# The last third of a hybrid decoder trunk: stage joins taken out, norms set between products, residual rows loaded earlier, sample rows in column halves

## The chip, the cores and the metric

The kernel runs on all 8 cores of one Trainium2 chip. A time is the device time, in microseconds (us), of the slowest core. TensorE is PE in the profile (its weight loads PEld), VectorE DVE, ScalarE ACT, GpSimd POOL (it issues the weight loads here), SyncE SP (it issues all other transfers).

## The reference

One trunk layer for prompts and samples that share weights, cut to the part that the change touches:

```python
    mixed = jax.nn.sigmoid(gate_a) * y_a + jax.nn.sigmoid(gate_b) * y_b
    x = x + mixed @ w_out
    hf = rmsnorm(x, g_norm2)
    x = x + jnp.square(jax.nn.relu(hf @ w_ff1)) @ w_ff2
    return x, s_gla_new.astype(s_gla.dtype), s_conv_new.astype(s_conv.dtype)
...
    y_prompt = rmsnorm(hp, g_final)
    y_sample = rmsnorm(hs, g_final)
```

Ahead of it stand a norm, the input projection, gated linear attention with its state, and a depthwise convolution of width 31. The model width is 2048, the MLP's 8192.

## The kernel before

Each core has 1088 rows: 1024 prompt rows in 8 blocks of 128, and 64 sample rows as a ninth block. Matrices are bf16 on TensorE with sums in float32. Each engine runs a program written by hand, in the order of the code; `Tally` objects are semaphores with planned values, and `Banks` plans which PSUM bank a group of products writes and who must have read it before (`free`). Five banks go round for products, two more (`tbank`) for transposes. `group` records every matmul of a plain group, so nearly all products carry its line, L645.

Weights come through two slots of 2 MB in bf16 (`wslot`, 16 x 512 per partition), filled in turn by POOL (L1883, converting from float32 on the way). POOL waits until the last group that reads a slot's old content (`last_group`) is done. So a load has the length of one stage of products to arrive.

The stages around the change, with their functions (`pe_mix`, `pe_mlp`, `act_mlp`, `dve_mlp`, `sp_program`):

1. The mixing: gates `gb` and the second product `pw`, four times each, in `pe_mix`. DVE writes the mixed rows, transposed, to `mixT` (L1823, L1825). `hT` (the normed input) is last read by `gb`, `oT` by the stage before.
2. Join 6. A `barrier` drains an engine and makes it wait until four engines have come.
3. Output projection: for each of 4 column groups `cg` of 512 and each of 9 row blocks, 16 matmuls (128 x 512 moving columns); DVE adds each result to the residual rows `x1` (named `x` in the profile; L1835). SP loads the residual rows, 8 x 1 MB and 0.5 MB, and the gain at the start of this stage, as `x1` lies where `hT` and `oT` were.
4. Join 7, then the norm: ACT squares and sums a block and makes its inverse root (`act_rms_stat`, L1096 to L1100), DVE multiplies by root and gain (L1457), PE turns the block with 16 transposes (L678), DVE and ACT copy the result to `hfT` (L1469, L1121).
5. MLP, 8 passes `g` over 1024 of its columns: `f1`, 8 x 3 groups of 16 matmuls (512, 512 and 64 moving columns), with ACT copying (L1441) and DVE squaring the positive part to `fT` (L1847); then `f2` in two halves, each 9 row blocks x 4 column groups x 4 matmuls, added to `x1` by DVE (L1860). In `f2` and in the output projection a row block is the stationary side, so the ninth, of 64 rows, uses 64 of the array's 128 columns, and streams as many moving columns (512) as a full one.
6. Join 8, then for 9 blocks the final norm: ACT as above, DVE's product with the gain to `yo` (L1869), SP's store (L1988).

The convolution, earlier in the program, has matmuls that use 32 array columns each, in turn on the four quarters of the columns (L972):

```python
                            ins = e.matmul(bk[32 * j:32 * j + 32, :], lhsT=lhsT, rhs=u4[cc % 2][:, j, c0:c0 + 512],
                                           start=(k == 0), stop=(k == 7))
```

The program begins with a norm whose transposes already stand between groups of products (`pe_block`, L688).

## Time and profile before

| | us |
|---|---|
| median of 3 runs (3110.79 to 3116.47) | 3111.11 |
| the profiled execution | 3110.44 |
| span of its slowest core, core 5, first to last instruction | 3108.6 |
| from join 6 to the first output product of column group 1 | 48.1 |
| the rest of the output projection | 96.0 |
| from its end to the first MLP product | 45.3 |
| MLP, 8 passes | 974.2 |
| from its end to the end of the span | 33.6 |

The profile is of one execution. PE's busy time counts the stretches in which a matmul was under way; a matmul lasts longer than the distance to the next one, so the distances, not the durations, give its price. A clock of 1.00 in a stretch means that TensorE was granted its full clock throughout.

### The profile page before, as it was taken

To read this page: it belongs to the slowest core of one execution; us is meant where nothing else is said; L and a number is where in the kernel's file an instruction comes from. 1 tells how busy PE (TensorE), PEld (TensorE's weight loads), DVE (VectorE), ACT (ScalarE), POOL (GpSimd) and SP (SyncE) were. 2 spreads that over 40 slices of the span, in tenths; PEclk is the share of its full clock that TensorE was granted. 3 is DMA by queue.
4 is the path that set the end of the run, shared out by engine and by line. 5 is a ranking of instruction groups with operands and counts; after the bars stand their busy time and mean duration, and the time that the engine had idled before them with its cause. 6 is when DMAs were issued, how large, how long until landed. Compare 5 with 4: busy or idle time off the path is not lost.

```text
span 3108.6 us, 46241 instructions; the slowest of 8 cores (3077.2 to 3108.6 us)
## 1 busy us (share of the span) xinstructions
PE 2803.8 (90%) x17092; PEld 1323.9 (43%) x17092; DVE 1129.9 (36%) x1871; ACT 738.6 (24%) x1393; POOL 158.1 (5%) x159
## 2 busy tenths in 40 slices
PE   2899998989986799978899999869999999999995
PEld 1344443434332355534344444334444444444442
DVE  2442152433424122203310222143553643644637
ACT  2441344434353111115431000041001001010012
POOL 0000010111111000000000000000000000000000
PEclk8999999999976899999999999979999999999998
DMA  9159156564564577753333445533343534435353
GB/s 217 28 127 150 21 156 144 134 162 112 157 121 149 133 143 142 142 118 55 55 55 59 77 80 133 107 54 55 55 81 61 77 65 72 69 68 82 55 82 129
DMA packets 225719, 309.50 MB, mean 100 GB/s; under 512 B 10864, under 2 KB 170096, under 8 KB 220673
## 3 DMA queue, kind: packets, MB, share of 16 engines
q0 software_dynamic: 163248, 163.65, 35.5%
q1 hardware_dynamic: 62255, 142.91, 15.1%
q8 instruction: 143, 2.34, 0.3%
q14 instruction: 73, 0.60, 0.1%
HBM read 398.62 MB, written 48.74 MB: 144 GB/s over the span
## 4 chain that ended last, share of the span: by engine, by line
PE 80%; DMA 10%; ACT 4%; issue 3%; DVE 2%; SPq 1%; DVEq 0%; ACTq 0%; POOL 0%; POOLq 0%
PE bank L645 62%; PE tbank L789 3%; PE bank L789 3%; DMA sg_s<-S 3%; DMA S<-sg_in 3%; PE bank L810 2%; PE tbank L810 2%; PE bank L972 2%; DMA wslot<-w_out 2%; DMA walr<-w_in 1%; PE bankOS L876 1%; ACT S0b L1303 1%; DMA wslot<-w_in 1%; ACT f_junk L1096 1%; PE bank L1004 0%
## 5 line engine op out<-in xcount | busy, mean ns | idle before, releaser
L645 PE MATMUL bank<-wslot,fT 128*128 128x512 bf16 (+1 forms) x2304 | 501.3, 379 | 0.0
L645 PE MATMUL bank<-hfT,wslot 128*128 128x512 bf16 (+1 forms) x3072 | 474.7, 318 | 0.8 <-ACT hfT L1121 0.8
L645 PE MATMUL bank<-hT,wslot 128*128 128x512 bf16 (+1 forms) x2560 | 470.8, 345 | 2.5 <-SPq L1993 2.5
L1860 DVE TENSOR_TENSOR x<-bank,x 128x512 f32<-128x512 f32 (+1 forms) x576 | 397.0, 691 | 100.4 <-DVE x L1860 71.1
L645 PEld LDWEIGHTS bank<-wslot,fT 128*128 128x128 bf16 (+1 forms) x2304 | 226.1, 99 | 271.6 <-issue 10.1
L645 PEld LDWEIGHTS bank<-hfT,wslot 128*128 128x128 bf16 x3072 | 230.9, 98 | 246.6 <-issue 5.7
L645 PEld LDWEIGHTS bank<-hT,wslot 128*128 128x128 bf16 x2560 | 218.2, 99 | 243.6 <-issue 11.6
L1441 ACT ACTIVATE xs<-bank 128x512 f32<-128x512 f32 (+1 forms) x192 | 83.9, 471 | 828.5 <-PE bank L645 828.4
L1847 DVE SCALAR_TENSOR_TENSOR fT<-bank,xs 128x512 bf16<-128x512 f32 (+1 forms) x192 | 97.0, 533 | 382.5 <-ACT xs L1441 382.5
L789 PE MATMUL bank<-wslot,hT 128*128 128x512 bf16 (+1 forms) x576 | 147.9, 391 | 0.9 <-DMA wslot<-w_in 0.9
L789 PE MATMUL tbank<-wslot,hT 128*128 128x512 bf16 (+1 forms) x576 | 148.3, 393 | 0.0
L645 PE MATMUL bank<-wslot,mixT 128*128 128x512 bf16 (+1 forms) x576 | 127.4, 383 | 16.7 <-DMA wslot<-w_out 14.7
L1696 DVE SCALAR_TENSOR_TENSOR S<-S,decS,bank 128x512 f32<-128x512 f32 x128 | 94.8, 746 | 90.0 <-PE bank L645 85.9
L645 PE MATMUL bank<-oT,wslot 128*128 128x512 bf16 (+1 forms) x768 | 118.9, 317 | 0.5 <-ACT mixT L1389 0.5
L645 PE MATMUL bank<-cb,wslot 128*128 128x512 bf16 (+1 forms) x768 | 118.6, 317 | 0.0
L1883 POOL DMA_DIRECT2D wslot<-w_in x46 | 52.9, 1153 | 1119.1 <-PE bank L645 491.3
L876 PE MATMUL bankOS<-S0b,QmT 128*64 128x512 bf16 x128 | 46.6, 451 | 67.0 <-ACT S0b L1303 67.0
L645 PEld LDWEIGHTS bank<-wslot,mixT 128*128 128x128 bf16 (+1 forms) x576 | 57.0, 100 | 86.8 <-issue 22.6
L1823 DVE TENSOR_TENSOR m<-bank,sgb 128x512 f32<-128x512 f32 (+1 forms) x48 | 25.6, 534 | 183.1 <-PE bank L645 183.1
L1303 ACT ACTIVATE S0b<-S 128x1024 bf16<-128x1024 f32 x64 | 67.4, 1053 | 77.3 <-DMA S<-sg_in 72.5
L645 PEld LDWEIGHTS bank<-oT,wslot 128*128 128x128 bf16 x768 | 58.0, 98 | 61.1 <-issue 0.7
L645 PEld LDWEIGHTS bank<-cb,wslot 128*128 128x128 bf16 x768 | 57.8, 98 | 60.4
(217 smaller groups left out, 2566.0 us busy)
## 6 DMA issues: line engine op xcount, KB each, us to landing
wslot<-w_ff POOLq DMA_DIRECT2D x32, 2048.0 KB, 15.4
wslot<-w_in POOLq DMA_DIRECT2D x22, 2048.0 KB, 19.6
S<-sg_in SPq DMA_DIRECT2D x64, 512.0 KB, 4.1
sg_s<-S SPq DMA_DIRECT2D x64, 512.0 KB, 3.2
u<-ub SPq DMA_DIRECT2D x256, 100.0 KB, 6.1
wslot<-w_in POOLq DMA_DIRECT2D x24, 1024.0 KB, 16.4
p_x<-x_pre SPq DMA_DIRECT2D x8, 1024.0 KB, 21.9
m_x<-x_main SPq DMA_DIRECT2D x8, 1024.0 KB, 11.0
```

The source lines that it names most:

```text
L645: ins = e.matmul(out, lhsT=l, rhs=r, start=(i == 0), stop=(i == n - 1))
L789: ins = e.matmul(fbank[B.of[key]][0:T, :], lhsT=hT[:, kc, tb * 128:tb * 128 + T], rhs=ws[:, kc, :], start=(kc == 0), stop=(kc == 15))
L810: ins = e.matmul(fbank[B.of[key]][:, 0:n], lhsT=ws[:, kc, c * 128:(c + 1) * 128], rhs=hT[:, kc, c0:c0 + n], start=(kc == 0), stop=(kc == 15))
L876: ins = e.matmul(bankOS[0:64, :], lhsT=QmT[:, dc, s, :], rhs=S0b[s % 2][:, dc, :], start=False, stop=(s == 15 and dc == 1))
L972: ins = e.matmul(bk[32 * j:32 * j + 32, :], lhsT=lhsT, rhs=u4[cc % 2][:, j, c0:c0 + 512], start=(k == 0), stop=(k == 7))
L1096: e.activation(out=junk[0:T, :], in_=x[0:T, :], func=AF.Square, accum_out=s[0:T, 0:1]).then_inc(ss_a.sem, 1)
L1303: e.activation(out=S0b[s % 2], in_=S0[s % 2], func=AF.Copy).then_inc(s0_bf.sem, 1)
L1441: e.activation(out=xs[i % 2][:, 0:n], in_=pbank[B.of[key]][:, 0:n], func=AF.Copy).then_inc(xs_ok.sem, 1)
L1696: e.scalar_tensor_tensor(out=S0[s % 2][:, dc, :], in0=S0[s % 2][:, dc, :], scalar=decS[:, dc * 16 + s:dc * 16 + s + 1], in1=pbank[B.of[key ...
L1847: e.scalar_tensor_tensor(out=fT[:, j, c0:c0 + n], in0=pbank[B.of[key]][:, 0:n], scalar=0.0, in1=xs[i % 2][:, 0:n], op0=ALU.max, op1=ALU.mu ...
L1860: e.tensor_tensor(out=x1[tb][0:T, cg * 512:(cg + 1) * 512], in0=pbank[B.of[key]][0:T, :], in1=x1[tb][0:T, cg * 512:(cg + 1) * 512], op=ALU ...
L1883: e.dma_start(out=dst, in_=src).then_inc(ld_w[slot_of[key]].sem, 16)
```

## The change

From the output projection on: joins 6, 7 and 8 go; engines wait for single results instead. The row blocks are taken in the order 4 to 7, 0 to 3, and the residual rows of blocks 4 to 7 are loaded at join 5 (when `oT` is free), those of 0 to 3 when the last `gb` product is done (`hT` free), sample rows and gains after the last `pw` product. ACT's sums, DVE's product with the gain, PE's transposes and their copies stand, block by block, between the products of the last column group and of the first `f1` pass, in an order written out by hand (`F_SEQ`, `TURN_OUT`, `TURN_F1`). The first `f1` pass begins with the second 512 rows. The 64 sample rows are kept as a tile of 128 partitions x 1024 (`x1p`), upper half of partitions for column groups 0 and 2, lower for 1 and 3; their products go in pairs (`side_by_side`), one on array columns 0 to 63, one on 64 to 127, with the same stationary rows and two moving column groups. A small product with a 0/1 matrix (`pair_sum`) adds the two halves' sums of squares. In the last pass both halves of `f2` are one group of 8 matmuls, sample rows first; the extra weights have a place of their own (`whome`), loaded during the first pass. The final norm of a block and its store stand between the products of later blocks, and the result is written in place.

```diff
@@ module
+OUT_TB = (4, 5, 6, 7, 0, 1, 2, 3)
+F_SEQ = (4, 8, 5, 6, 7, 0, 1, 2, 3)
+F1_FIRST = ([(j, t) for t in (1, 0, 2) for j in range(4)] + [(j, t) for j in range(4, 8) for t in (1, 0, 2)])
+F1_REST = [(j, t) for j in range(8) for t in range(3)]
+F1_ALL = [(g, j, t) for g in range(8) for j, t in (F1_REST if g else F1_FIRST)]
+TURN_OUT = {7: (4,), 0: (5,), 1: (8, 6), 2: (7,), 3: (0,)}
+TURN_F1 = {0: 1, 1: 2, 2: 3}
...
@@ build_program: tensors
+    x1 = several("x1_", R1, 4, (D,), F32) + several("x1_2", R2, 4, (D,), F32)
+    x1p = at("x1p", R3, (1024,), F32)
...
+    whome = at("whome", R3 + 4096, (16, 512), BF16)
...
@@ build_program: loads, last_group
+            if (g, half) != (7, 1):
+                loads.append((("f2", g, half), [(w_ff2_v[:, k0:k0 + 4, :], -1, 0)]))
...
+        if kind == "out":
+            return (kind, i, OUT_TB[-1]) if i % 2 else ("outp", i // 2)
...
@@ pe_mix, pe_mlp
-        barrier(e, 6)
+        def turn(b):
+            e.wait_ge(*h_ok.at(("f", b)))
+            src = f_h[F_SEQ.index(b) % 2]
+            for g in range(1 if b == 8 else 2):
+                key = ("fT", b, g)
+                free(e, key)
+                for j in range(8):
+                    ins = e.transpose(out=pbank[B.of[key]][:, j * 128:(j + 1) * 128],
+                                      in_=src[:, (8 * g + j) * 128:(8 * g + j + 1) * 128], identity=ident_b)
+                ins.then_inc(mm.sem, 1)
+
+        def pair_sum(k, i):
+            e.wait_ge(*ss_a.at((k, 8, "sum")))
+            key = ("pair", k)
+            free(e, key)
+            group(e, key, pbank[B.of[key]][:, 0:2], [(pair, pss[i])])
+
+        def side_by_side(key, pairs):
+            free(e, key)
+            bk = pbank[B.of[key]]
+            n = len(pairs)
+            for i, (l, left, right) in enumerate(pairs):
+                e.matmul(bk[0:64, :], lhsT=l, rhs=left, start=(i == 0), stop=(i == n - 1))
+                ins = e.matmul(bk[64:128, :], lhsT=l, rhs=right, start=(i == 0), stop=(i == n - 1))
+            ins.then_inc(mm.sem, 1)
+
+        e.wait_ge(*m1_ok.end())
+        e.wait_ge(*pss_z.end())
+        e.wait_ge(*ld_pair.end())
         for cg in range(4):
             ws = slot(("out", cg))
             e.wait_ge(*ld_w[slot_of[("out", cg)]].at(("out", cg)))
-            for tb in range(9):
-                T = rows(tb)
+            if cg % 2:
+                w0 = slot(("out", cg - 1))
+                side_by_side(("outp", cg // 2), [(mixT[:, kc, 1024:1088], w0[:, kc, :], ws[:, kc, :]) for kc in range(16)])
+            for tb in OUT_TB:
                 key = ("out", cg, tb)
                 free(e, key)
-                group(e, key, pbank[B.of[key]][0:T, :],
-                      [(mixT[:, kc, tb * 128:tb * 128 + T], ws[:, kc, :]) for kc in range(16)])
-        barrier(e, 7)
-        pe_transpose_rms(e, "f", 9, f_h, "fT")
-        e.wait_ge(*rdd.at(("fT", 8, 2)))
-        e.wait_ge(*rda.at(("fT", 8, 3)))
+                group(e, key, pbank[B.of[key]],
+                      [(mixT[:, kc, tb * 128:(tb + 1) * 128], ws[:, kc, :]) for kc in range(16)])
+                if cg == 3:
+                    if tb == 5:
+                        pair_sum("f", 0)
+                    for b in TURN_OUT.get(tb, ()):
+                        turn(b)
         for g in range(8):
+            for n, (j, t) in enumerate(F1_REST if g else F1_FIRST):
+                wkey = ("f1", g, j // 4)
                 ws = slot(wkey)
-                e.wait_ge(*ld_w[slot_of[wkey]].at(wkey))
-                for c in range(4):
-                    for t, (c0, n) in enumerate(TG):
-                        key = ("f1", g, half * 4 + c, t)
-                        free(e, key)
-                        group(e, key, pbank[B.of[key]][:, 0:n],
-                              [(ws[:, kc, c * 128:(c + 1) * 128], hfT[:, kc, c0:c0 + n]) for kc in range(16)])
+                c = j % 4
+                c0, w = TG[t]
+                if n in (0, 12):
+                    e.wait_ge(*ld_w[slot_of[wkey]].at(wkey))
+                if g == 0 and n in (0, 4, 8):
+                    b = {0: 7, 4: 3, 8: 8}[n]
+                    if b < 8:
+                        e.wait_ge(*rdd.at(("fT", b, 0)))
+                        e.wait_ge(*rda.at(("fT", b, 1)))
+                    else:
+                        e.wait_ge(*rda.at(("fT", 8, 0)))
+                key = ("f1", g, j, t)
+                free(e, key)
+                group(e, key, pbank[B.of[key]][:, 0:w],
+                      [(ws[:, kc, c * 128:(c + 1) * 128], hfT[:, kc, c0:c0 + w]) for kc in range(16)])
+                if g == 0 and n in TURN_F1:
+                    turn(TURN_F1[n])
+            if g == 7:
+                break
...
+                for q in range(2):
+                    side_by_side(("f2p", g, half, q),
+                                 [(fT[:, half * 4 + c, 1024:1088], ws[:, c, q * 1024:q * 1024 + 512],
+                                   ws[:, c, q * 1024 + 512:(q + 1) * 1024]) for c in range(4)])
+        ws2 = (slot4(("f2", 7, 0)), slot4(("f2", 7, 1)))
+        e.wait_ge(*ld_w[slot_of[("f2", 7, 0)]].at(("f2", 7, 0)))
+        e.wait_ge(*ld_f2z.end())
+        e.wait_ge(*rdd.at(("f1", 7, 7, 2)))
+        for q in range(2):
+            side_by_side(("f2p", 7, 1, q),
+                         [(fT[:, j, 1024:1088], ws2[j // 4][:, j % 4, q * 1024:q * 1024 + 512],
+                           ws2[j // 4][:, j % 4, q * 1024 + 512:(q + 1) * 1024]) for j in range(8)])
+        for tb in range(8):
+            for cg in range(4):
+                key = ("f2", 7, 1, tb, cg)
+                free(e, key)
+                group(e, key, pbank[B.of[key]],
+                      [(fT[:, j, tb * 128:(tb + 1) * 128], ws2[j // 4][:, j % 4, cg * 512:(cg + 1) * 512]) for j in range(8)])
+            if tb == 0:
+                pair_sum("y", 1)
...
@@ act_mlp
+        e.wait_ge(*rdd.at(("outp", 1)))
+        e.wait_ge(*pss_z.end())
+        pair_square("f", 0, f_junk[:, 0:1024])
+        stat(4)
+        pair_root("f", f_ss[1])
+        stat(5)
+        stat(6)
+        kept(4)
+        stat(7)
+        kept(5)
+        stat(0)
+        kept(8)
+        kept(6)
+        stat(1)
+        kept(7)
+        stat(2)
+        kept(0)
+        stat(3)
+        for i in range(len(F1_ALL)):
+            copied(i)
+            if i in TURN_F1:
+                kept(TURN_F1[i])
...
@@ dve_mlp
+        def scaled(b):
+            n = F_SEQ.index(b)
+            e.wait_ge(*ss_a.at(("f", b, "r")))
+            if n >= 2:
+                e.wait_ge(*mm.at(("fT", F_SEQ[n - 2], 0 if F_SEQ[n - 2] == 8 else 1)))
...
+        add_pair(1)
+        add(4, 3)
+        add(5, 3)
+        e.wait_ge(*ld_gb.at("f"))
+        scaled(4)
+        add(6, 3)
+        scaled(8)
+        add(7, 3)
+        scaled(5)
+        kept(4)
+        add(0, 3)
+        kept(5)
+        scaled(6)
+        add(1, 3)
...
+        for tb in range(8):
+            add2(7, 1, tb, 0)
+            add2(7, 1, tb, 1)
+            if tb == 1:
+                final(8)
+                final(0)
+            elif tb > 1:
+                final(tb - 1)
+            add2(7, 1, tb, 2)
+            add2(7, 1, tb, 3)
+        final(7)
@@ pool_program
+            if loads[i][0] == ("f1", 1, 0):
+                e.wait_ge(*mm.at(("fT", 3, 1)))
+                e.wait_ge(*h_ok.at(("f", 3)))
+                e.dma_start(out=slot4(("f2", 7, 1)), in_=w_ff2_v[:, 60:64, :]).then_inc(ld_f2z.sem, 16)
@@ sp_program
+        for tb in (4, 5, 6, 7):
+            rows_in(tb)
+        e.dma_start(out=pair, in_=pair_in).then_inc(ld_pair.sem, 16)
+        e.wait_ge(*mm.at(("gb", 3, 3, 2)))
+        for tb in (0, 1, 2, 3):
+            rows_in(tb)
+        e.wait_ge(*mm.at(("pw", 3, 3, 2)))
+        for dst, part in halves(x_smp, x1p):
+            e.dma_start(out=dst, in_=part).then_inc(ld_x1[8].sem, 16)
+        gains(g_n2, f_gb, f_gbp, ld_gb.sem)
+        e.wait_ge(*h_ok.at(("f", 3)))
+        gains(g_fin, y_gb, y_gbp, ld_gy.sem)
+        e.wait_ge(*y_ok.at(8))
...
```

Where the instructions now stand. PE, from the last column group of the output projection on (`x16` are 16 in a row; `wslot_43`, `_44` are the two slots, `f_h_*` the two normed blocks). Before:

```order
L645 MATMUL bank<-wslot_44,mixT 128x512 x128
L645 MATMUL bank<-wslot_44,mixT 64x512 x16
L678 MATMUL tbank<-ident_b,f_h_189 128x128 x16
L678 MATMUL tbank<-ident_b,f_h_190 128x128 x16
...
L678 MATMUL tbank<-ident_b,f_h_189 128x64 x16
L645 MATMUL bank<-hfT,wslot_43 128x512 x32
```

Of the change:

```order
L709 MATMUL bank<-wslot_44,mixT 128x512 x32
L709 MATMUL bank<-pss_209,pair_sb 128x2
L709 MATMUL bank<-wslot_44,mixT 128x512 x32
L1125 MATMUL tbank<-ident_b,f_h_190 128x128 x16
L709 MATMUL bank<-wslot_44,mixT 128x512 x16
L1125 MATMUL tbank<-ident_b,f_h_190 128x128 x16
L709 MATMUL bank<-wslot_44,mixT 128x512 x16
L1125 MATMUL tbank<-ident_b,f_h_191 128x128 x24
```

The transposes of a block moved from behind all products to behind the third product group after its own; the row of 24 is the sample block (8) and block 6.

DVE at the same place (`x_0_178` to `x_3_181` are residual blocks 0 to 3, `x_20_182` to `x_23_185` blocks 4 to 7). Before:

```order
L1835 TENSOR_TENSOR x_23_185<-bank,x_23_185 128x512
L1835 TENSOR_TENSOR x_8_186<-bank,x_8_186 64x512
L1457 SCALAR_TENSOR_TENSOR f_h_189<-x_0_178,f_ss_192,f_gb 128x2048
L1457 SCALAR_TENSOR_TENSOR f_h_190<-x_1_179,f_ss_193,f_gb 128x2048
L1469 COPY hfT<-tbank 128x4x128 x2
L1457 SCALAR_TENSOR_TENSOR f_h_189<-x_2_180,f_ss_194,f_gb 128x2048
```

Of the change:

```order
L2016 TENSOR_TENSOR x_21_183<-bank,x_21_183 128x512
L2035 SCALAR_TENSOR_TENSOR f_h_190<-x_20_182,f_ss_193,f_gb 128x2048
L2016 TENSOR_TENSOR x_22_184<-bank,x_22_184 128x512
L2032 SCALAR_TENSOR_TENSOR f_h_191<-x1p,f_ss_194,f_gbp 128x1024
L2016 TENSOR_TENSOR x_23_185<-bank,x_23_185 128x512
L2035 SCALAR_TENSOR_TENSOR f_h_190<-x_21_183,f_ss_195,f_gb 128x2048
L2041 COPY hfT<-tbank 128x8x128
L2016 TENSOR_TENSOR x_0_178<-bank,x_0_178 128x512
L2041 COPY hfT<-tbank 128x8x128
L2035 SCALAR_TENSOR_TENSOR f_h_191<-x_22_184,f_ss_196,f_gb 128x2048
L2016 TENSOR_TENSOR x_1_179<-bank,x_1_179 128x512
```

The products with the gain and the copies moved between the adds; the one of block 6 (`x_22_184`) writes the buffer that held the sample block, ahead of the add of block 1.

PE in the first pass of `f2`, both halves. Before:

```order
L645 MATMUL bank<-wslot_43,fT 128x512 x128
L645 MATMUL bank<-wslot_43,fT 64x512 x16
L645 MATMUL bank<-wslot_44,fT 128x512 x128
L645 MATMUL bank<-wslot_44,fT 64x512 x16
L645 MATMUL bank<-hfT,wslot_43 128x512 x32
```

Of the change:

```order
L709 MATMUL bank<-wslot_43,fT 128x512 x128
L1140 MATMUL bank<-wslot_43,fT 64x512
L1141 MATMUL bank<-wslot_43,fT 64x512
...
L709 MATMUL bank<-wslot_44,fT 128x512 x128
L1140 MATMUL bank<-wslot_44,fT 64x512
L1141 MATMUL bank<-wslot_44,fT 64x512
```

The 16 sample matmuls of a half became 8 pairs, one (L1140) writing partitions 0 to 63, one (L1141) 64 to 127 of the same bank.

## Rows read from the trace of the kernel before

**Rows 1.** The page's part 1: busy us (share of the span), instructions.

```profile
PE 2803.8 (90%) x17092; PEld 1323.9 (43%) x17092; DVE 1129.9 (36%) x1871; ACT 738.6 (24%) x1393; POOL 158.1 (5%) x159
```

**Rows 2.** Stretches: us from:to, length, busy per engine, clock, DMA share, GB/s.

```profile
1911.40:1959.50 48.10, 31.38 (x145) 14.19 (x146) 7.65 (x13) 0.00 (x0) 2.28 (x2) 0.90 1.00 263
1959.50:2055.50 96.00, 96.00 (x432) 42.78 (x432) 17.97 (x26) 0.00 (x0) 2.28 (x2) 0.98 0.40 61
2055.50:2100.80 45.30, 18.77 (x145) 12.81 (x146) 28.50 (x28) 32.42 (x55) 1.14 (x1) 0.54 0.31 47
2100.80:2161.10 60.30, 60.30 (x383) 29.02 (x384) 11.29 (x22) 9.90 (x23) 0.75 (x1) 0.98 0.20 36
2223.70:2282.70 59.00, 59.00 (x384) 28.74 (x384) 12.08 (x24) 9.99 (x23) 1.91 (x2) 1.00 0.46 72
3075.00:3108.60 33.60, 0.00 (x0) 0.00 (x0) 21.13 (x10) 21.61 (x36) 0.00 (x0) 0.57 0.78 297
```

**Rows 3.** PE's timeline, mixing and output projection: start, length, instruction, idle before.

```profile
1881.72 29.66 PE L645 MATMUL bank<-cb,wslot 128*128 128x512 bf16 x192
1913.45 31.36 PE L645 MATMUL bank<-wslot,mixT 128*128 128x512 bf16 x144 [2.06 <-ACTq L1993]
1959.48 96.02 PE L645 MATMUL bank<-wslot,mixT 128*128 128x512 bf16 x432 [14.68 <-DMA wslot<-w_out]
```

**Rows 4.** PE's groups by shape (stationary, moving): busy us, mean ns, idle.

```profile
L645 PE MATMUL bank<-wslot,fT 128*64 128x512 bf16 x256 | 58.3, 380 | 0.0
L645 PE MATMUL bank<-wslot,mixT 128*64 128x512 bf16 x64 | 14.6, 380 | 0.0
```

**Rows 5.** PE's timeline in the convolution.

```profile
1211.33 3.64 PE L972 MATMUL bank<-u,dg 128*32 128x512 bf16 x64
1214.81 0.48 PE L976 MATMUL bank<-u,dg 128*32 128x64 bf16 x32
```

**Rows 6.** PE's weight loads by shape.

```profile
L645 PEld LDWEIGHTS bank<-wslot,fT 128*64 128x64 bf16 x256 | 26.8, 110 | 30.5 <-issue 6.8
L972 PEld LDWEIGHTS bank<-u,dg 128*32 128x32 bf16 x1024 | 26.3, 97 | 41.2 <-issue 16.9
```

**Rows 7.** PE's timeline in the first stage, a turned block between products.

```profile
205.11 1.06 PE L688 MATMUL tbank<-ident_b,m_h 128*128 128x128 bf16 x16
206.01 1.89 PE L645 MATMUL bank<-kdec,hn 128*128 128x512 bf16 x8
```

**Rows 8.** Timeline of ACT and DVE in the norm, one block.

```profile
2062.87 1.90 ACT L1096 ACTIVATE f_junk<-x 128x2048 bf16<-128x2048 f32 x1
2063.07 2.35 DVE L1457 SCALAR_TENSOR_TENSOR f_h<-x,f_ss,f_gb 128x2048 bf16<-128x2048 f32 x1 [0.22 <-ACT f_ss L1100]
2065.34 0.20 ACT L1100 ACTIVATE f_ss<-f_ss 128x1 f32<-128x1 f32 x1
```

**Rows 9.** Copies of turned blocks, first stage (line L1475, L1128): ns min/median/max.

```profile
L1475 DVE COPY hpT<-tbank x8: 680/684/691, 46.1 to 106.0; 128x1024 bf16<-128x1024 bf16 x8
L1128 ACT ACTIVATE hpT<-tbank x8: 1006/1024/1025, 46.9 to 106.1; 128x1024 bf16<-128x1024 bf16 x8
```

**Rows 10.** The two passes over an `f1` result (lines L1441, L1847).

```profile
L1441 ACT ACTIVATE xs<-bank x192: 217/597/598, 2105.9 to 3012.6; 128x512 f32<-128x512 f32 x128, 128x64 f32<-128x64 f32 x64
L1847 DVE SCALAR_TENSOR_TENSOR fT<-bank,xs x192: 214/692/694, 2106.6 to 3013.5; 128x512 bf16<-128x512 f32 x128, 128x64 bf16<-128x64 f32 x64
```

**Rows 11.** Timeline of the end, all engines.

```profile
3075.14 0.68 DVE L1860 TENSOR_TENSOR x<-bank,x 64x512 f32<-64x512 f32 x1 [0.18 <-PE bank L645]
3075.96 1.91 ACT L1096 ACTIVATE y_junk<-x 128x2048 bf16<-128x2048 f32 x1 [63.10 <-DVEq L1993]
3102.28 0.52 SPq L1988 DMA_DIRECT2D y_smp<-yo  x1
```

**Rows 12.** DMA issues: KB each, median us to landing.

```profile
wslot<-w_pw POOLq DMA_DIRECT2D x4, 2048.0 KB, 14.3
x<-x_main SPq DMA_DIRECT2D x8, 1024.0 KB, 22.2
```

More of the change, by code:

```diff
@@ L108, in build_program @@
     consts = din("consts", [128, CW])
+    pair_in = din("pair", [128, 128])
     y_main = dout("y_main", [1024, D])
@@ L603, in build_program @@
         st_sgp.plan(h)
-    plan_rms(9, "f")
-    plan_rms(9, "y")
+    for k, seq in (("f", F_SEQ), ("y", (8, 0, 1, 2, 3, 4, 5, 6, 7))):
+        for b in seq:
+            (y_ok if k == "y" else h_ok).plan(b if k == "y" else (k, b))
+    for b in (8, 4, 80, 5, 6, 7, 0, 1, 2, 3):
+        if b != 80:
+            ss_a.plan(("f", b, "sum"))
+        if b != 8:
+            ss_a.plan(("f", b % 72, "ln"))
+            ss_a.plan(("f", b % 72, "r"))
+    for k in ((8, "sum"), (0, "sum"), (0, "ln"), (0, "r"), (8, "ln"), (8, "r")):
+        ss_a.plan(("y",) + k)
+    for b in range(1, 8):
+        for what in ("sum", "ln", "r"):
+            ss_a.plan(("y", b, what))
+    pss_z.plan(0)
+    pss_z.plan(1)
+    ld_pair.plan(0)
+    ld_f2z.plan(0)
     for i in range(2):
@@ new lines, in add2 @@
+        def add2(g, half, tb, cg):
+            key = ("f2", g, half, tb, cg)
+            e.wait_ge(*mm.at(key))
+            if g == 7:
+                e.wait_ge(*rdd.at(("f2", 6, 1, tb, cg)))
+            elif half:
+                e.wait_ge(*rdd.at(("f2", g, 0, tb, cg)))
+            elif g:
+                e.wait_ge(*rdd.at(("f2", g - 1, 1, tb, cg)))
+            e.tensor_tensor(out=x1[tb][:, cg * 512:(cg + 1) * 512], in0=pbank[B.of[key]],
+                            in1=x1[tb][:, cg * 512:(cg + 1) * 512], op=ALU.add).then_inc(rdd.sem, 1)
@@ new lines, in add2_pair @@
+        def add2_pair(g, half, q):
+            key = ("f2p", g, half, q)
+            e.wait_ge(*mm.at(key))
+            if g == 7:
+                e.wait_ge(*rdd.at(("f2p", 6, 1, q)))
+            elif half:
+                e.wait_ge(*rdd.at(("f2p", g, 0, q)))
+            elif g:
+                e.wait_ge(*rdd.at(("f2p", g - 1, 1, q)))
+            e.tensor_tensor(out=x1p[:, q * 512:(q + 1) * 512], in0=pbank[B.of[key]],
+                            in1=x1p[:, q * 512:(q + 1) * 512], op=ALU.add).then_inc(rdd.sem, 1)
@@ new lines, in final @@
+        def final(b):
+            e.wait_ge(*ss_a.at(("y", b, "r")))
+            if b == 8:
+                e.scalar_tensor_tensor(out=x1p, in0=x1p, scalar=f_ss[0][:, 3:4], in1=y_gbp,
+                                       op0=ALU.mult, op1=ALU.mult).then_inc(y_ok.sem, 1)
+            else:
+                e.scalar_tensor_tensor(out=x1[b], in0=x1[b], scalar=y_ss[b % 4][:, 2:3], in1=y_gb,
+                                       op0=ALU.mult, op1=ALU.mult).then_inc(y_ok.sem, 1)
+        e.wait_ge(*m1_ok.end())
@@ new lines, in dve_mlp @@
+        for i in range(2):
+            e.memset(pss[i], 0.0).then_inc(pss_z.sem, 1)
+        for cg in range(3):
+            if cg == 1:
+                add_pair(0)
+            for tb in OUT_TB:
+                add(tb, cg)
+        add_pair(1)
[12 more added lines that the diff above has]
+        add(1, 3)
@@ L1839, in dve_mlp @@
+        scaled(7)
+        kept(6)
+        add(2, 3)
+        scaled(0)
+        kept(7)
+        add(3, 3)
+        scaled(1)
+        kept(0)
+        scaled(2)
         i = 0
         for g in range(8):
[L1841 to L1849 removed]
+            for n in range(24):
+                relu2(i)
+                if i in TURN_F1:
+                    kept(TURN_F1[i])
+                    if i == 0:
+                        scaled(3)
+                i += 1
+            if g == 7:
+                break
@@ L1873, in pool_program @@
+        for q in range(2):
+            add2_pair(7, 1, q)
+        e.wait_ge(*ld_gy.end())
+        for tb in range(8):
+            add2(7, 1, tb, 0)
[8 more added lines that the diff above has]
+        final(7)
     def pool_program(e):
```

275 lines of the change are left out of this document (167 added, 108 removed).

## The prediction

> **What bounds the kernel now.** I read the busy times first: PE is busy 90% of the span [rows 1], so only PE's gaps and PE's own work are worth anything, and I look for both from the output projection on. The stretches come next [rows 2], for where PE is not busy and what clock it had; then PE's timeline for what ended each gap [rows 3]; then distances between matmuls for prices, as their durations overlap. The reader is to see three holes. At the start of the output projection PE waits 14.68 us for the second weight slot [rows 3], in a stretch whose DMA share is 1.00 [rows 2]: 8.5 MB of residual rows and 1 MB of gain are loaded there beside 2 MB of weights. Then 45.3 us pass between the last output product and the first MLP product, with 18.77 us of PE at a clock of 0.54 [rows 2]; that is the norm. And at the end PE does nothing for 33.6 us [rows 2]. Between them PE has no hole, and there its work itself is the bound.
>
> **The price of a matmul.** 144 matmuls take 31.36 us [rows 3]: 0.218 us for 512 moving columns. The sample matmuls, with 64 stationary columns, cost no less: 58.3 us for 256, 14.6 us for 64 [rows 4] (0.228 us, ends included).
>
> **Sample rows in pairs.** 64 + 256 = 320 single matmuls [rows 4] become 160 pairs. The nearest row for a pair is the convolution: 64 matmuls on four quarters of the columns start at 1211.33, what follows starts at 1214.81 [rows 5], so four side by side take 3.48 / 16 = 0.218 us, the price of one. A pair of halves is a milder case of the same thing, so I take 0.218 us for a pair: 160 x 0.218 = **34.9 us saved**. Bounds: that, and nothing saved. Weight loads do not forbid it: a 64-column load lasts 110 ns, a 32-column one 97 ns [rows 6], and in the convolution four loads of all 128 rows disappear behind each 0.218 us. Two of 110 ns are 0.22 us even end to end, so the margin is thin.
>
> The Trainium skill (TensorE: Matmul & The Clock Gate, section Part 3 on packing small matmuls) says that a weight load runs beside matmuls in flight only where the row group differs. Both halves here use all rows, so by that rule both loads of a pair stand outside the streams, and the sum below would come to 3038 us. The convolution's rows speak against it.
>
> **The start of the output projection.** Residual rows 4 to 7 now load beside `gb`/`pw`, rows 0 to 3 beside the last `pw`. Each set of 4 MB meets one weight load (`pw` 0, `out` 0). All 9.5 MB and the 2 MB of weights landed within the stretch of 48.1 us [rows 2]; pro rata 4 + 2 MB want 25.1 us, or 28.5 us if weights count by the 4 MB read. A stage of products gives 29.66 us [rows 3]. So I take no wait there, and the second slot then meets only 2 MB of sample rows and gains: **14.7 us saved**. The 2.06 us at the join stay, as PE still waits for DVE's last mixed rows. The first gap had cost clock too: 432 matmuls took 96.0 us at 0.98 [rows 2] against 432 x 0.218 = 94.2: **1.8 us saved**.
>
> **The norm.** The 45.3 us go. In their place PE gets the transposes within the products: 16 at full clock take 206.01 - 205.11 = 0.90 us [rows 7]; 8 blocks and half a one are 7.7 us. The small product of the sample sums I put at 0.3 us (bounds 0 and the 1.06 us of a whole turned block [rows 7]). Does the norm keep up? Per block in the last column group DVE does an add of 0.68 [rows 11], a gain product of 2.35 [rows 8] and a copy of 0.68 [rows 9]: 3.7 us. ACT needs from 2062.87 to 2065.54 for its sum and root [rows 8], 2.7 us, and 1.0 us for a copy [rows 9]: 3.7 us too. PE takes 16 x 0.218 + 0.90 = 4.4 us per block. So it fits, by about 0.7 us. I stepped the hand-written order through with these durations and found one wait: two buffers hold normed blocks, so DVE's gain product of block 6 needs the sample block's transposes, which PE reaches only just ahead of block 6's own. PE then waits one gain product, 2.4 us. Sum: 45.3 - 7.7 - 0.3 - 2.4 = **34.9 us saved**. The first `f1` pass took 60.3 us against 59.0 later [rows 2], as its clock began low; it now begins warm: **1.3 us saved**. A wait moved onto PE's queue holds every product behind it; the ones queued behind block 6's transposes are two output groups.
>
> **The last pass.** With both halves in one group, PE begins `f2` with the sample rows right after the last `f1` group, so an ACT copy and a DVE product, 0.60 + 0.69 [rows 10], and some 0.1 us of handing over, lie open: **1.4 us lost**. The 36 adds that DVE saves were beside PE's work and are worth nothing by themselves; they make room for its gain products: per block 4 x 0.68 + 2.35 = 5.1 us against PE's 32 x 0.218 = 7.0 us. The extra weight load sits in the first passes, when a slot load has a stage of some 30 us and takes about 14.3 us [rows 12]: no cost.
>
> **The end.** Only block 7 remains behind the last product: hand-over 0.18, 0.2 for DVE being held by block 6's gain product, the last add 0.68, ACT's 2.67, DVE's 2.35, three hand-overs of 0.1, and the store. From its issue the last one took 3108.6 - 3102.28 = 6.3 us [rows 2, 11]; that was 0.5 MB, and I take the same for 1 MB with nothing beside it. Together 12.7 us instead of 33.6: **20.9 us saved**. DVE's wait for the gain and eight of nine blocks go with it; what is late next is the store itself.
>
> **The sum.** 34.9 + 14.7 + 1.8 + 34.9 + 1.3 - 1.4 + 20.9 = 107.1 us. Against the profiled execution's 3110.44 us that is 3003.3, so 3003 us. This execution lies 0.7 us below the median of the runs, which I leave out.
>
> **Rivals.**
> - *Norm late* (3022 us). The order of waits leaves more than the one wait: each of the other eight turned blocks waits a gain product too, 8 x 2.35 = 18.8 us. For it: a margin of 0.7 us per block, and each engine strictly in order, so one late step passes to the next. Against: PE's transposes stand three product groups behind their block's add, which is 10 us for a chain of 0.7 + 2.7 + 2.4.
> - *Loads late* (3017 us). The weights that meet residual rows get little of the DMA engines until these are in: 22.2 us for a block's landing in a crowd, then 14.3 for a weight load [rows 12], 36.5 against 29.7, twice: 13.7 us. For it: the wait of 14.68 us before was just this. Against: that was with 9.5 MB, not 4.
> - *Pairs no faster than singles* (3038 us): 34.9 us are missing, because the halves do not run together or their loads stay open. Against it: [rows 5].
> - *Slower than before* (3125 us). Every change of half empties the array: load and matmul in a row, 110 + 380 ns [rows 4, 6], for 320 of them 156.8 us, where I count 34.9. That eats the whole gain and 15 us more; it decides from 107.1 / 320 = 0.335 us above half a pair's price, 0.44 us per matmul. Against it again the convolution, which changes quarter with every matmul.
> - *The change does not do it*: ends of stages stay joined, since PE waits for `m1_ok` ahead of the output projection and `final` needs every add. The first I kept in the sum; the second holds one block only.
>
> **How the numbers follow.** My forecast 0.76, norm late 0.11, loads late 0.05, pairs no faster 0.05, slower 0.02, anything else 0.01. Within the forecast the small terms move it by 7 us either way: below, no wait at block 6 (2.4), no gap at the join (2.1), nothing for the last pass and the sample product (1.4, 0.3), a store 1 us quicker; above, the clock terms not coming (3.1), a pair at 0.23 instead of 0.218 (1.9), a slower store. So 2996 at the low end. At the high end 3024 takes in the late norm and the late loads and leaves out the pairs' failure. A measurement of this kernel tells some 0.2%, 6 us, from no change. All cases but the slower one are over 60 us faster: faster 0.97, same 0.01, slower 0.02.
>
> **What would show it.** In the profile of the changed kernel: pairs 0.22 us apart, the two of a pair starting almost together; no wait for `w_out` on PE, and `x` landed before its first add; nearly no PE gap between the last output group and `f1` but one of 2.4 us ahead of block 6's transposes; clock 0.98 to 1.00 from 1913 us to the last product; passes 3.5 us shorter than before (16 pairs for 32 singles); and 12 to 13 us after the last product. It would be wrong if the pairs stood 0.44 us apart, if PE's waits for normed blocks came to more than 10 us, or if PE waited for `pw` or `out` weights.

## The result and the profile after

The changed kernel took 2991.0 us (2990.2 and 2991.8), the kernel before 3111 us: a ratio of 0.961 [0.959, 0.964]. Two of the change's four runs were disturbed (a lower clock on one die or both) and are left out, as such runs are below. That is 12 us less than the 3003 us forecast, and 5 us below the low end of the range.

The profiled execution took 2990.2 us, with 2988.5 us of span on core 5. PE is busy for less time than in [rows 1], and for more of the span:

```profile
PE 2748.3 (92%) x17088; PEld 1300.8 (44%) x17088; DVE 1077.1 (36%) x1795; ACT 737.8 (25%) x1389; POOL 158.1 (5%) x159
```

The stretches of core 5, with the columns of [rows 2]: the wait at the start, the output projection with the norm in it, the first `f1` pass with three turned blocks, the rest of the MLP, the end.

```profile
1900.71:1902.76 2.05, 0.00 (x1) 0.03 (x2) 1.24 (x6) 0.00 (x0) 1.14 (x1) 1.00 0.43 76
1902.76:2028.54 125.78, 123.07 (x666) 58.54 (x667) 38.42 (x45) 25.12 (x42) 3.60 (x4) 1.00 0.47 83
2028.54:2090.21 61.67, 61.67 (x436) 31.45 (x434) 20.63 (x30) 16.54 (x31) 1.71 (x2) 1.00 0.50 95
2090.21:2977.70 887.49, 885.96 (x5000) 414.37 (x4996) 451.43 (x687) 93.25 (x203) 27.25 (x29) 1.00 0.43 77
2977.70:2988.50 10.80, 0.36 (x2) 0.00 (x0) 3.59 (x4) 2.50 (x4) 0.00 (x0) 0.75 0.47 194
```

The clock is 1.00 from the first output product to the last product, where it had been 0.54 in the norm and 0.98 around it. PE misses 2.71 us of the second stretch and 1.53 us of the fourth, and nothing else.

PE's timeline shows both, and the pairs (L1140 writes the left half, L1141 the right):

```profile
1902.76 27.79 PE L709 MATMUL bank<-wslot,mixT 128*128 128x512 bf16 x128 [2.35 <-DVE pss L2089]
1930.47 0.40 PE L1140 MATMUL bank<-wslot,mixT 128*64 128x512 bf16 x1
1930.48 0.40 PE L1141 MATMUL bank<-wslot,mixT 128*64 128x512 bf16 x1
1930.71 0.38 PE L1140 MATMUL bank<-wslot,mixT 128*64 128x512 bf16 x1
1930.72 0.38 PE L1141 MATMUL bank<-wslot,mixT 128*64 128x512 bf16 x1
...
2006.94 1.06 PE L1125 MATMUL tbank<-ident_b,f_h 128*128 128x128 bf16 x16
2007.84 3.62 PE L709 MATMUL bank<-wslot,mixT 128*128 128x512 bf16 x16
2011.29 1.06 PE L1125 MATMUL tbank<-ident_b,f_h 128*128 128x128 bf16 x16
2012.18 3.62 PE L709 MATMUL bank<-wslot,mixT 128*128 128x512 bf16 x16
2015.64 0.61 PE L1125 MATMUL tbank<-ident_b,f_h 128*128 128x128 bf16 x8
2018.96 1.05 PE L1125 MATMUL tbank<-ident_b,f_h 128*128 128x128 bf16 x16 [2.71 <-DVE f_h L2035]
```
```profile
2914.83 2.57 PE L709 MATMUL bank<-hfT,wslot 128*128 128x512 bf16 x25
2918.92 0.38 PE L1140 MATMUL bank<-wslot,fT 128*64 128x512 bf16 x1 [1.53 <-DVE fT L2051]
```

The two of a pair start 0.01 us apart and the 16 pairs of a group 0.218 us apart on average (1930.47 to 1933.74 for 15 steps). No row waits for `w_out`: the 14.68 us of [rows 3] are gone, the 2.06 us at the join (now 2.35) are still there. A product group and a turned block take 4.35 us (2006.94 to 2011.29).

And the timeline of the end, all engines:

```profile
2977.04 1.03 PE L709 MATMUL bank<-whome,fT 128*128 128x512 bf16 x4
...
2977.66 1.28 DVE L2063 TENSOR_TENSOR x<-bank,x 128x512 f32<-128x512 f32 x2
2977.81 6.82 SPq L2289 DMA_DIRECT2D y_main<-x  x2
2979.09 1.91 ACT L1222 ACTIVATE y_junk<-x 128x2048 bf16<-128x2048 f32 x1 [4.22 <-DVE x L2063]
...
2981.87 2.35 DVE L2084 SCALAR_TENSOR_TENSOR x<-x,y_ss,y_gb 128x2048 f32<-128x2048 f32 x1 [2.94 <-ACT y_ss L1226]
```

The last product ends at 2978.07, DVE's product at 2984.22, the span at 2988.5. So 10.4 us are left of 33.6 [rows 2], of which 4.3 us are the store.

Where the time came from, on core 5 in both traces (first and last products by their starts; the forecast's terms are sorted into the stretch in which they lie):

| stretch, us | before | after | difference | forecast |
|---|---|---|---|---|
| start to first output product | 1913.4 | 1902.8 | -10.7 | 0 |
| to the first MLP product | 187.3 | 125.8 | -61.5 | -61.1 |
| to the last product | 973.8 | 949.1 | -24.7 | -25.1 |
| to the end | 34.0 | 10.8 | -23.2 | -20.9 |

(61.1 = 32 pairs x 0.218 + 14.7 + 1.8 + 34.9 + 2.7, as three of the turned blocks counted at the norm lie in the first `f1` pass; 25.1 = 128 pairs x 0.218 + 1.3 - 1.4 - 2.7.) From the first output product on it is -109.4 against a forecast of -107.1. That fit is core 5's, the core the forecast was made from; core by core the difference is 103.1 to 111.0 us. The other 10.7 us lie ahead of everything that the change touches. Its first instruction of its own is SP's load of residual rows, and the two kernels are apart long before, at the first product of the convolution (1069.32 us before, 1058.72 after); from there to the first output product they take the same time. Before, then after:

```profile
0.00:1069.32 1069.32, 889.60 (x4414) 403.74 (x4415) 378.49 (x628) 412.50 (x758) 91.19 (x95) 0.89 0.57 128
1069.32:1913.45 844.13, 793.89 (x6586) 393.93 (x6584) 184.97 (x403) 188.09 (x352) 34.32 (x30) 0.98 0.52 92
```
```profile
0.00:1058.72 1058.72, 884.66 (x4414) 402.89 (x4414) 378.14 (x628) 412.30 (x758) 91.17 (x95) 0.90 0.57 130
1058.72:1902.76 844.04, 792.61 (x6586) 393.55 (x6584) 184.87 (x405) 188.06 (x352) 34.32 (x30) 0.98 0.55 102
1664.02 2.46 SPq L2261 DMA_DIRECT2D x<-x_main  x4
```

### The profile page after: what moved, and what is told of

Same layout as the page of the kernel before. It is cut to its first block, busy times and chain, and to the rows that moved or that the text cites. A ratio compares the mean times of both kernels' runs of the same rounds, so it can differ in the third digit from the quotient of the medians.

```text
span 2988.5 us, 45900 instructions; the slowest of 8 cores (2968.1 to 2988.5 us)
## 1 busy us (share of the span) xinstructions
PE 2748.3 (92%) x17088; PEld 1300.8 (44%) x17088; DVE 1077.1 (36%) x1795; ACT 737.8 (25%) x1389; POOL 158.1 (5%) x159
## 4 chain that ended last, share of the span: by engine, by line
PE 83%; DMA 8%; ACT 3%; issue 2%; DVE 2%; SPq 1%; DVEq 0%; ACTq 0%; POOL 0%; POOLq 0%
PE bank L709 63%; PE tbank L855 4%; PE bank L855 3%; DMA sg_s<-S 3%; DMA S<-sg_in 2%; PE bank L876 2%; PE tbank L876 2%; PE bank L1038 2%; DMA walr<-w_in 1%; PE bank L1140 1%; PE bankOS L942 1%; ACT S0b L1429 1%; DMA wslot<-w_in 1%; PE tbank L754 1%; PE bank L1070 1%
## 5 line engine op out<-in xcount | busy, mean ns | idle before, releaser
L709 PE MATMUL bank<-wslot,fT 128*128 128x512 bf16 x1920 | 422.0, 379 | 0.0
L2063 DVE TENSOR_TENSOR x<-bank,x 128x512 f32<-128x512 f32 x480 | 330.3, 691 | 92.3 <-DVE x L2063 50.1
L709 PEld LDWEIGHTS bank<-wslot,fT 128*128 128x128 bf16 x1920 | 186.6, 98 | 226.2 <-issue 3.3
L709 PE MATMUL bank<-wslot,mixT 128*128 128x512 bf16 x512 | 111.8, 379 | 2.4 <-DVE pss L2089 2.4
L709 PEld LDWEIGHTS bank<-oT,wslot 128*128 128x128 bf16 x768 | 58.0, 98 | 61.1 <-issue 0.7
L1870 DVE SCALAR_TENSOR_TENSOR S_all<-S_all,gdec,bank 128x512 f32<-128x512 f32 x64 | 47.8, 746 | 97.0 <-PE bank L709 95.0
```

The lines of the kernel that those rows point to most:

```text
L709: ins = e.matmul(out, lhsT=l, rhs=r, start=(i == 0), stop=(i == n - 1))
L1870: e.scalar_tensor_tensor(out=S_all[:, h, dc, :], in0=S_all[:, h, dc, :], scalar=gdec[tb % 2][:, dc * 2:dc * 2 + 1], in1=pbank[B.of[key]], ...
L2063: e.tensor_tensor(out=x1[tb][:, cg * 512:(cg + 1) * 512], in0=pbank[B.of[key]], in1=x1[tb][:, cg * 512:(cg + 1) * 512], op=ALU.add).then_i ...
```

## The experiments

Times are compared as ratios to the kernel before, run on the same chip. For sizes I use the stretch from the first output product to the end, whose length on a core nearly repeats: it is 1085.7 us, or 1087.0 to 1087.4, on all sixteen cores of two profiled executions of the change (1190.1 to 1198.0 on the 24 cores of three executions of the kernel before).

### Are the 10.7 us chance?

*The change again*, nothing edited:

> The change again, unaltered. From the first output product to the end its profile was 109.4 us shorter than before (predicted 107.1); another 10.7 us were gained ahead of it, in stages that the change does not touch. Theory (chance): those stages differ by some 10 us from execution to execution, so this profile's first output product lies anywhere from 1900 to 1915 us, and the ratio to the kernel before comes out nearer 0.965, 3002 us. Rival (the change moved them): the first output product comes by 1904 us again and the ratio stays at 0.961.

Measured: 2995.5 us (2993.6 to 3000.6), 0.9650 [0.9634, 0.9666]. From the first output product on 1085.7 us again; that product lay at 1909.8 us on the slowest core, 7.0 us later than in the first profile.

*The kernel before again*, nothing edited:

> The kernel before again, unaltered. Chance: its first output product lies well away from 1913.4 us, by 5 us or more, and its state-transfer stage (747 to 755 us there on the slowest core) with it; ratio 1.000. Rival: it comes within 3 us of 1913.4 again; ratio 1.000.

Measured: 0.9999 [0.9986, 1.0012]. First output product at 1910.0 us on the slowest core: 3.4 us from 1913.4, between the two bounds.

*The kernel before with the added input.* The change has a new 64 KB input, which could shift where other data lie; here the kernel before gets it and does not use it.

```diff
+    pair_in = din("pair", [128, 128])
...
+    pair = at("pair_sb", AC + 11040, (128,), F32)
...
+        e.dma_start(out=pair, in_=pair_in).then_inc(ld_pair.sem, 16)
```

> The kernel before with the change's new input, a 128 x 128 table of 64 KB, placed among the inputs as in the change and loaded once, but not used. Chance: no difference beyond 0.2%, ratio 1.000. Rival (the new input shifts where the other inputs lie in memory, and the state transfers run faster): 8 to 11 us less, ratio 0.997, the first output product by 1904 us.

Measured: 1.0003 [0.9989, 1.0016], first output product at 1913.4 us. The input moves nothing.

So the 10.7 us are chance, a spread between executions. In the thirteen profiled executions of this study the slowest core's first output product lies between 1902.8 and 1914.5 us; the first profile of the kernel before (1913.4) is near the top, that of the change is the lowest.

### What do the pairs give?

*The halves one after the other*: all products of the left half, then all of the right.

```diff
             for i, (l, left, right) in enumerate(pairs):
                 e.matmul(bk[0:64, :], lhsT=l, rhs=left, start=(i == 0), stop=(i == n - 1))
+            for i, (l, left, right) in enumerate(pairs):
                 ins = e.matmul(bk[64:128, :], lhsT=l, rhs=right, start=(i == 0), stop=(i == n - 1))
```

> The change with each pair's left products all issued first and then all right ones, so that two neighbours never use different column halves. Theory (the gain of the pairs is that two halves stream at once): 160 x 0.218 = 35 us slower than the change, about 3026 us, and neighbours 0.216 us apart. Rival (the pairs gain for another reason, such as fewer adds on VectorE or fewer array mode changes): within 5 us of the change.

Measured: 0.9688 [0.9668, 0.9708], but from the first output product on only some 8 us more (1093.8 to 1095.5). Neither expectation holds. PE's timeline on core 3 in a group of the output projection (L1142 is now the right half):

```profile
1933.38 2.99 PE L1140 MATMUL bank<-wslot,mixT 128*64 128x512 bf16 x13
1936.00 0.40 PE L1142 MATMUL bank<-wslot,mixT 128*64 128x512 bf16 x1
1936.21 0.38 PE L1140 MATMUL bank<-wslot,mixT 128*64 128x512 bf16 x1
...
1936.64 0.38 PE L1140 MATMUL bank<-wslot,mixT 128*64 128x512 bf16 x1
1936.67 2.97 PE L1142 MATMUL bank<-wslot,mixT 128*64 128x512 bf16 x13
```

The first right product starts beside left product 13, while left products 14, 15 and 16, which come earlier in the program, have not begun: PE takes a product of the other half up to three places out of order. A group of 16 and 16 so takes 28 steps where pairs take 16, and two such groups cost 2 x 12 x 0.215 = 5.2 us more. In the MLP's groups of 4 and 4 every left product finds a right one within three places:

```profile
2127.64 0.40 PE L1140 MATMUL bank<-wslot,fT 128*64 128x512 bf16 x1
2127.66 0.40 PE L1142 MATMUL bank<-wslot,fT 128*64 128x512 bf16 x1
2127.89 0.38 PE L1140 MATMUL bank<-wslot,fT 128*64 128x512 bf16 x1
```

so the MLP got only 1.3 us longer, 0.9 of them in the last pass, whose groups are of 8 and 8. The remaining 1.7 us are a clock that fell behind the wait of 2.71 us ahead of block 6, on all eight cores (below). The run does not take the pairs away, and so does not price them.

The Trainium skill (TensorE: Matmul & The Clock Gate, section Part 3) says that matmuls start and end strictly in program order. This trace differs, for the starts, by the rows above; the measurement decides.

*Both products of a pair in one half*: the same 320 products, all on columns 0 to 63. This kernel leaves out the sample rows' column groups 1 and 3 as sums of their own; their products are added to those of groups 0 and 2.

```diff
-                e.matmul(bk[0:64, :], lhsT=l, rhs=left, start=(i == 0), stop=(i == n - 1))
-                ins = e.matmul(bk[64:128, :], lhsT=l, rhs=right, start=(i == 0), stop=(i == n - 1))
+                e.matmul(bk[0:64, :], lhsT=l, rhs=left, start=(i == 0), stop=False)
+                ins = e.matmul(bk[0:64, :], lhsT=l, rhs=right, start=False, stop=(i == n - 1))
```

> The change with both products of a pair on array columns 0 to 63, into one sum: the sample rows' column groups 1 and 3 are added to 0 and 2 instead of standing on their own. Theory (a pair costs one product because two halves stream at once; with the halves one after the other PE still let the last three left products run beside the first right ones, which is why that cost only 12 us): now 160 x 0.216 = 35 us slower than the change, ratio to the kernel before 0.976, no two matmuls closer than 0.21 us. Rival (only part of the gain is the streaming, the rest fewer adds and fewer mode changes): some 12 us slower again, ratio 0.969.

Measured: 0.9737 [0.9703, 0.9771]; 1120.1 us from the first output product on on four cores, 34.4 us more than the change (on the others 1121.7 to 1123.4, with the clock loss told at the end). In PE's timeline the two no longer start together:

```profile
1944.07 0.38 PE L1141 MATMUL bank<-wslot,mixT 128*64 128x512 bf16 x1
1944.29 0.38 PE L1140 MATMUL bank<-wslot,mixT 128*64 128x512 bf16 x1
1944.50 0.38 PE L1141 MATMUL bank<-wslot,mixT 128*64 128x512 bf16 x1
```

0.215 us each, so 160 x 0.215 = 34.4 us. The whole gain of the pairs is that the halves stream at once.

### The early loads and the norm

*All residual rows loaded after the last `pw` product*, as in the kernel before:

```diff
-        for tb in (4, 5, 6, 7):
-            rows_in(tb)
         e.dma_start(out=pair, in_=pair_in).then_inc(ld_pair.sem, 16)
         e.wait_ge(*mm.at(("gb", 3, 3, 2)))
-        for tb in (0, 1, 2, 3):
-            rows_in(tb)
         e.wait_ge(*mm.at(("pw", 3, 3, 2)))
+        for tb in (4, 5, 6, 7, 0, 1, 2, 3):
+            rows_in(tb)
```

> The change with all residual rows loaded after the last mixing product, as before, and all else kept. Theory: the second slot's weights again share the DMA engines with 8.5 MB, PE waits some 15 us for them with the clock falling after: 14 to 17 us slower than the change, ratio 0.970. Rival (other parts of the change cover the loads): within 3 us of the change, ratio 0.965.

Measured: 0.9692 [0.9660, 0.9724]. The stretch from the first output product to the first MLP product is 140.9 to 146.2 us instead of 125.8, so 15 to 20 us more. PE's waits and the two stretches around the longest of them, core 1:

```profile
PE bank L1140 <- DMA wslot<-w_out: 14.4, 1, 14.4
```
```profile
1940.01:1954.42 14.41, 0.00 (x1) 0.03 (x2) 0.69 (x1) 0.00 (x0) 0.00 (x0) 0.67 0.95 216
1954.42:1960.04 5.62, 5.62 (x33) 2.67 (x33) 0.00 (x0) 0.00 (x0) 0.00 (x0) 0.63 0.01 3
```

The wait of before is back with nearly its old length, and behind it the 16 pairs take 5.62 us at a clock of 0.63, where they took 3.58 (1930.47 to 1934.05): 14.4 + 2.0 us, the two terms of the forecast (14.7 and 1.8).

*The norm behind the products*: adds first, then the products with the gain; transposes of the blocks 4, 8, 5, 6, 7, 0 behind the last output product.

```diff
-TURN_OUT = {7: (4,), 0: (5,), 1: (8, 6), 2: (7,), 3: (0,)}
+TURN_OUT = {3: (4, 8, 5, 6, 7, 0)}
...
-        add(4, 3)
-        add(5, 3)
+        for tb in OUT_TB:
+            add(tb, 3)
         e.wait_ge(*ld_gb.at("f"))
         scaled(4)
-        add(6, 3)
         scaled(8)
-        add(7, 3)
         scaled(5)
```

> The change with the transposes of the first six turned blocks behind the last output product instead of between products, adds first on VectorE, no joins; the last three blocks stay in the first MLP pass. Theory: VectorE sets the pace of a block with 2.35 + 0.68 us and some 0.15 of handing over, so PE gets six blocks in about 20 us instead of 7.7 us (5.0 of transposes, 2.7 of waiting), and the clock falls: 12 to 15 us slower than the change, ratio 0.969. Rival (it was the join that cost, not the place): within 3 us of the change.

Measured: 0.9688 [0.9658, 0.9717]; the same stretch is 140.1 to 142.4 us, 14.3 us or more above the change. So the place between the products is worth 14 us or more of the norm's 34.9; the rest, which this run keeps (no join, ACT's sums beside the products, three blocks turned within `f1`), it doesn't split.

### The two waits that are left

*The sample block turned early*, behind block 4 instead of beside block 6, so that block 6's product with the gain finds its buffer free:

```diff
-TURN_OUT = {7: (4,), 0: (5,), 1: (8, 6), 2: (7,), 3: (0,)}
+TURN_OUT = {7: (4, 8), 0: (5,), 1: (6,), 2: (7,), 3: (0,)}
```

> The change with the sample block's transposes moved up behind those of block 4, two product groups earlier (ScalarE's copy of it moved with them). Theory (VectorE's product for block 6 waits for the buffer that the sample block holds): PE's one wait of 2.7 us in the last column group goes, and nothing takes its place: 2.7 us less from the first output product to the first MLP product; the ratio, 0.964, can't tell that from 0.965. Rival (the order is full and a wait appears elsewhere): that stretch stays at 126 us.

Measured: 0.9643 [0.9610, 0.9676]; the stretch is 127.7 to 131.0 us, not shorter. PE's timeline on core 0:

```profile
2022.95 0.82 PE L1125 MATMUL tbank<-ident_b,f_h 128*128 128x128 bf16 x8 [3.21 <-DVE hfT L2041]
2023.56 5.13 PE L709 MATMUL bank<-wslot,mixT 128*128 128x512 bf16 x16
```

The wait of 2.71 us went, and one of 3.21 us came, behind which 16 products took 4.97 us (2023.56 to 2028.53, clock 0.69) instead of 3.45: the transposes need the bank that DVE's copy of block 4 empties, and that copy stands behind DVE's product for block 5.

*The same, and DVE's copy first*:

```diff
-        scaled(5)
         kept(4)
+        scaled(5)
```

> As the run with the sample block turned early, and with VectorE's copy of block 4's kept input put ahead of block 5's scaling. Theory (there the sample block's transposes waited for that copy, which stood behind the scaling): TensorE's wait at this place falls from 2.7 us (the change) and 3.2 us (sample block turned early) to about 0.9 us, and the stretch from the first output product to the first MLP product is 123.5 to 125 us instead of 125.8. Rival (another release comes as late): the wait stays above 2 us and the stretch at 126 us or more. By the whole time the two can't be told apart (under 0.1%).

Measured: the wait is 0.65 us and the stretch 123.7 us on six of eight cores, as expected; the ratio, 0.9632 [0.9609, 0.9654], can't tell it from the change. On the two other cores it is 125.3 and 125.6, as the clock fell at the join there.

```profile
2009.36 0.61 PE L1125 MATMUL tbank<-ident_b,f_h 128*128 128x128 bf16 x8 [0.65 <-DVE hfT L2041]
2009.80 3.62 PE L709 MATMUL bank<-wslot,mixT 128*128 128x512 bf16 x16
```

*And the last pass's sample pairs behind row block 0* (the sums, adds and the final order follow):

```diff
-        e.wait_ge(*rdd.at(("f1", 7, 7, 2)))
-        for q in range(2):
-            side_by_side(("f2p", 7, 1, q),
...
+        e.wait_ge(*rdd.at(("f1", 7, 7, 0)))
...
             if tb == 0:
+                e.wait_ge(*rdd.at(("f1", 7, 7, 2)))
+                for q in range(2):
+                    side_by_side(("f2p", 7, 1, q),
...
-            if tb == 1:
+            if tb == 2:
                 final(8)
```

> As the run with the copy first, and in the last pass the sample rows' pairs come behind row block 0 instead of ahead of it, so that TensorE waits for row block 7's activation of the pass before last in a later place. Theory: the wait of 1.5 us ahead of the last pass is gone too, nothing else moves, and from the first output product on the time is about 1082.5 us instead of 1085.7; ratio to the kernel before about 0.001 below that of the change. Rival (the wait moves behind the first block of the pass, or the sample block's finish comes later and the end with it): 1085 us or more from the first output product on.

Measured: 0.9640 [0.9616, 0.9663] and, from the first output product on, 1082.0 us on four cores and 1083.6 on the others, against 1085.7 and 1087.4. All of PE's waits from the one ahead of that product on, on core 3 (us in total, times, longest):

```profile
PE bank L710 <- DVE pss L2094: 2.4, 1, 2.4
PE tbank L1126 <- DVE hfT L2046: 0.6, 1, 0.6
```

The wait of 1.5 us is gone and nothing else moved. This is the best version here, by 3.7 us in the stretch; in the time it can't be told from the change.

### The end

*DVE's nine final products behind the last add*:

```diff
-            if tb == 1:
-                final(8)
-                final(0)
-            elif tb > 1:
-                final(tb - 1)
             add2(7, 1, tb, 2)
             add2(7, 1, tb, 3)
-        final(7)
+        for b in (8, 0, 1, 2, 3, 4, 5, 6, 7):
+            final(b)
```

> The change with VectorE's nine final gain products put behind the last addition of the last row block, in the order 8, 0, 1 to 7, instead of each behind its own addition. Theory (the end is short because each block is finished and stored as soon as its sum is there): eight more products of about 2.35 us stand between the last addition and the last store, so the stretch from the last product to the end grows from 10.8 us to some 27 to 30 us; from the first output product on about 1103 us instead of 1085.7, ratio to the kernel before about 0.97. Rival (the end is set by the landing of the last store and little else, so that the products' place doesn't matter): the stretch grows by less than 5 us.

Measured: 0.9708 [0.9681, 0.9735]; the end takes 27.1 to 29.1 us instead of 10.8. DVE's timeline, core 2:

```profile
2989.05 1.28 DVE L2081 SCALAR_TENSOR_TENSOR x1p<-x1p,f_ss,y_gbp 128x1024 f32<-128x1024 f32 x1
2990.24 18.19 DVE L2084 SCALAR_TENSOR_TENSOR x<-x,y_ss,y_gb 128x2048 f32<-128x2048 f32 x8
```

Eight products in a row take 18.19 us. In the change seven of these, and the sample block's, lie between the adds, and the end is 16.3 to 18.3 us shorter.

## Why the time lay below the range

**The step that failed** is the start of the sum: "Against the profiled execution's 3110.44 us that is 3003.3", and a range that moves only by "the small terms". It took the stages ahead of the change as fixed. They are not: their length on the slowest core was 1902.8 to 1914.5 us in thirteen profiles, and the execution that I started from was near the top of that, while the change's was the lowest. This gives 10.7 of the 13.1 us by which the profiled execution missed the forecast. The other execution of 2991.8 us has no profile; both lie below the 2993.6 to 3000.6 us of the change run again. The range needed a term for it, and the runs shown, 3110.79 to 3116.47, hid its size; the runs of the same kernel later lay between 3100.4 and 3120.2, with one at 3125.7. The profile before could have shown it: in that one execution the eight cores' first output products lie between 1886.8 and 1913.4 us. With the change run again the ratio, 0.9650, is that of the forecast, 3003 / 3111.1 = 0.9653.

What makes those stages longer or shorter is settled in part. On core 5 two of PE's waits there explain 9.0 us: those for `S0b` in the attention's state and that for the first weights (us in total, times, longest). Before, then after:

```profile
PE bankOS L876 <- ACT S0b L1303: 67.0, 24, 8.2
PE tbank L688 <- DMA walr<-w_in: 45.0, 1, 45.0
```
```profile
PE bankOS L942 <- ACT S0b L1429: 60.7, 25, 9.9
PE tbank L754 <- DMA walr<-w_in: 42.3, 1, 42.3
```

Both wait for a load in the end (`S0b` is made from a state that is loaded). The 104 cores of the thirteen profiles say the same: they begin the convolution at 1035.7 to 1070.8 us, and from there to the first output product all take 843.0 to 846.8 us; the waits for `S0b` come to 45.8 to 73.4 us and go with the start of the convolution (correlation 0.89). In every profile the two cores of each of the pairs 0 and 1, 2 and 3, 4 and 5, 6 and 7 begin the convolution 8.8 to 28.9 us apart, and either may be the later one; in any other pairing some come within 4 us. This puts most of the spread in the waits for the state, on one core of each pair, and the time is that of the latest of eight. Why one core of a pair falls behind, no run here shows.

**A term mis-sized.** The end was put at 12.7 us and took 10.4. The chain is the one forecast; the last store, put at 6.3 us from the one of 0.5 MB in [rows 11], landed 4.2 us after its issue, and that is 2.1 of the 2.3 us.

**The other terms.**
- *The pairs*: 34.9 us forecast, 34.4 measured by taking the halves away. Of the rule cited there (Trainium skill, TensorE: Matmul & The Clock Gate, section Part 3, on weight loads and row groups): both halves use all rows, and the loads (109 to 110 ns in the change) still lie under the streams, two products in 0.218 us. The trace does not agree with that sentence; nor did the trace before, where products of 128 stationary columns, each with its own load of 98 to 99 ns on all rows, stand 0.218 us apart.
- *The start*: 14.7 + 1.8 forecast, 14.4 + 2.0 when the loads are put back. The wait at the join stayed, as forecast.
- *The norm*: one wait, ahead of block 6, 2.4 us forecast and 2.71 measured; 0.90 us per turned block (2006.94 to 2007.84); the sample sums' product 0.14 us where 0.3 stood. Norm late (3022 us) did not come about: 4.35 us per block against 3.7 of DVE and ACT was enough.
- *The last pass*: 1.4 us lost forecast, 1.53 measured. *The first `f1` pass*: 61.67 less 3 x 0.90 us is 59.0, against 60.3: 1.3, as forecast.
- *Loads late* (3017 us) and *slower* (3125 us): no wait for `out` weights, no gap between pairs.

## What to carry to other kernels

Before a forecast is given a range, ask how much the stages that the change leaves alone differ from run to run and from core to core; here that was more than all the doubt about the change itself. Measure a change by the stretch from the place where it acts to the end, in which a few us can be read that no median of whole runs shows. When a wait is removed by moving one instruction, look at what the moved one needs as well: here it met a bank that a copy, one place too late on another engine, had not emptied.
